# Norm factors as a square root and a reciprocal, sums of squares taken in other places, and three norms of block 1 whose first weight tiles are multiplied without the factor

**Profiler page.** How to read it: one execution, slowest core, us unless ns; L and a number is a source line. 1 busy time by engine, 2 the same in 40 slices (tenths; PEclk the granted TensorE clock), 3 DMA queues, 4 the chain that set the end, 5 groups by cost and what they waited for, 6 DMA issues and landing times.

```text
span 2758.5 us, 39866 instructions
## 1 busy us (share of the span) xinstructions
PE 2653.4 (96%) x16424; PEld 2341.2 (85%) x16424; DVE 1635.0 (59%) x2684; ACT 1146.8 (42%) x1775; POOL 0.3 (0%) x5
## 2 busy tenths in 40 slices
PE   7999899999999999999999999999999999998998
PEld 6999899999989998888874687888888888876998
DVE  6655677656666785556641555556665445576554
ACT  6455544545544453222242533323242322446443
POOL 0000000000000000000000000000000000000000
PEclk9999999999999999999999999999999999999999
DMA  5543477544355763445521024445534445331554
GB/s 180 181 139 115 156 234 225 185 134 160 124 176 182 226 210 129 151 140 160 164 81 61 24 69 130 137 152 158 156 118 150 138 147 170 111 130 55 172 181 129
DMA packets 113908, 402.81 MB, mean 146 GB/s; under 512 B 12352, under 2 KB 15552, under 8 KB 113600
## 3 DMA queue, kind: packets, MB, share of 16 engines
q1 hardware_dynamic: 113728, 400.26, 44.9%
HBM read 399.17 MB, written 1.05 MB: 145 GB/s over the span
## 4 chain that ended last, share of the span: by engine, by line
PE 90%; DVE 4%; ACT 4%; issue 1%; DMA 0%; SPq 0%; DVEq 0%; ACTq 0%
PE psum L558 26%; PE psum L560 26%; PE psum L559 26%; PE psum L905 3%; PE psum L939 2%; ACT L1212 1%; DVE wlo L1577 1%; ACT whi L1145 1%; PE psum L1006 1%; DVE arena L1631 1%; PE psum L980 1%; DVE HLO L1636 1%; PE psum L950 0%; PE psum L962 0%; DVE arena L2135 0%
## 5 line engine op out<-in xcount | busy, mean ns | idle before, releaser
L558 PE MATMUL psum<-HHI,whi 128*128 128x256 f32 (+1 forms) x3560 | 1143.4, 321 | 45.3 <-DVE HLO L1704 17.3
L559 PE MATMUL psum<-HLO,whi 128*128 128x256 f32 (+1 forms) x3560 | 1131.4, 318 | 0.0
L560 PE MATMUL psum<-HHI,wlo 128*128 128x256 f32 (+1 forms) x3560 | 1130.9, 318 | 0.0
L1577 DVE TENSOR_TENSOR wlo<-wring,whi 128x1024 fp32r<-128x1024 f32 x589 | 706.7, 1223 | 364.1 <-ACT whi L1145 361.9
L1145 ACT ACTIVATE whi<-wring 128x1024 fp32r<-128x1024 f32 x589 | 606.1, 1055 | 404.7 <-PE psum L560 388.5
L558 PEld LDWEIGHTS psum<-HHI,whi 128*128 128x128 f32 x3560 | 688.7, 193 | 99.3 <-issue 28.0
L559 PEld LDWEIGHTS psum<-HLO,whi 128*128 128x128 f32 x3560 | 689.0, 194 | 44.0 <-issue 1.4
L560 PEld LDWEIGHTS psum<-HHI,wlo 128*128 128x128 f32 x3560 | 688.4, 193 | 41.8
L558 PE MATMUL psum<-HIDHI,whi 128*128 128x256 f32 (+1 forms) x1122 | 368.9, 329 | 0.0
L559 PE MATMUL psum<-HIDLO,whi 128*128 128x256 f32 (+1 forms) x1122 | 368.1, 328 | 0.0
L560 PE MATMUL psum<-HIDHI,wlo 128*128 128x256 f32 (+1 forms) x1122 | 368.1, 328 | 0.0
(11 more groups left out here) (280 smaller groups left out, 1824.8 us busy)
## 6 DMA issues: line engine op xcount, KB each, us to landing
wring<-ffn_in SPq DMA_DIRECT2D x264, 512.0 KB, 4.2
wring<-mod_w SPq DMA_DIRECT2D x144, 512.0 KB, 4.4
wring<-ffn_out SPq DMA_DIRECT2D x96, 448.0 KB, 3.9
wring<-w_proj SPq DMA_DIRECT2D x66, 512.0 KB, 3.8
wring<-w_gate SPq DMA_DIRECT2D x64, 512.0 KB, 4.2
wring<-ffn_out SPq DMA_DIRECT2D x48, 512.0 KB, 4.3
wring<-w_up SPq DMA_DIRECT2D x20, 512.0 KB, 3.5
wring<-w_out SPq DMA_DIRECT2D x16, 512.0 KB, 3.5
```

The lines of the kernel that those rows point to most:

```text
L558: mm(out_, w[0], a[0], start=start, stop=False)
L559: mm(out_, w[0], a[1], start=False, stop=False)
L560: return mm(out_, w[1], a[0], start=False, stop=stop)
L1577: TTN(wlo[:, i, :], wring[:, raw_slot(tag, k), :], whi[:, i, :].bitcast(F32), ALU.subtract).then_inc(sem("weights_lo"), 1)
```

**Starting point.**

| | before |
|---|---|
| median of 3 runs | 2761.53 us |
| profiled execution | 2760.29 us |
| its span | 2758.5 us |
| PE busy | 2653.4 us (96%) |
| DVE busy | 1635.0 us (59%) |
| ACT busy | 1146.8 us (42%) |
| share of PE in the chain that ended last | 90% |
| mean granted TensorE clock | 0.986 |

**Task.**

```python
def rms_norm(x, g):
    xf = x.astype(jnp.float32)
    y = xf * lax.rsqrt(jnp.mean(xf * xf, axis=-1, keepdims=True) + NORM_EPS)
    return (y * g.astype(jnp.float32)).astype(x.dtype)
...
def swiglu(h, w_in, w_out):
    gate, up = jnp.split(h @ w_in, 2, axis=-1)
    return (jax.nn.silu(gate) * up) @ w_out
...
    # first block (block 1)
    for l in range(DEPTH):                  # DEPTH = 2
        h = rms_norm(x, ln1[l])
        x = x + mixer_block(h, ...)         # 33 projection lots, four branches, gates, merge
        h = rms_norm(x, ln2[l])
        x = x + swiglu(h, w_ffn_in[l], w_ffn_out[l])
```

**Modification.** Every factor is now one square root on ScalarE (`root`, with the table loaded ahead by `root_table`) and one reciprocal in place on VectorE (`invert`). For three norms of block 1 (the first norm of layer 1, the second norm of both layers) the residual tiles times the gain alone are split as they are finished (`raw_hi`, `raw_lo`). TensorE opens the next stage's first three lots with these tiles (`open_raw`) and sums the squares behind the second of the eight tiles. VectorE multiplies what these lots gave by the factor as it leaves PSUM. The fourth lot takes the normed tiles one by one. In the stages with halves three sums of squares move (behind tile 3 instead of 2, into the middle of a lot instead of behind it, and behind lot 13 instead of 12), and splits and squares change places around the factor. The diff, cut to its core; other callers of `rsqrt` call `root` in its place, with `invert` ahead of their first use of the factor on VectorE.

```diff
@@ -351,12 +351,19 @@
         HIDLO1 = sb("HIDLO1", [P, FT, SEQ], F32R, at=arena_at + FT * SEQ)
         S1 = carve([("S", 2, SEQ)], 2 * FT * SEQ)["S"]
 
+
+
+        RAWHI, RAWLO = (sb(name, [P, KT, SEQ], F32R, at=arena_at + m1["end"] + a) for name, a in (("RAWHI", 2048), ("RAWLO", 4096)))
+
         T1, SQ1 = (carve([("b", KT, SEQ)], at)["b"] for at in (m1["end"], m1["end"] + 6144))
...
         def first(tag):
             return tag[0] in ("n1", "n2")
+
+        def raw_open(tag):
+            return first(tag) and tag != ("n1", 0)
 
...
@@ -559,6 +566,22 @@
                 mm(out_, w[0], a[1], start=False, stop=False)
                 return mm(out_, w[1], a[0], start=False, stop=stop)
 
+            def open_raw(tag, keys, norm):
+
+                for j, key in enumerate(keys):
+                    pe.wait_ge(*lo_ready(tag, j))
+                    pe.wait_ge(*bank_free(key))
+                for c in range(KT):
+                    pe.wait_ge(*done("raw_ready", (norm, c)))
+                    for j, key in enumerate(keys):
+                        w = split_blocks(tag, j, KT, P)
+                        last = mm3(bank_of(key)[:, 0:SEQ], (w[0][:, c, :], w[1][:, c, :]), (RAWHI[:, c, :], RAWLO[:, c, :]),
+                                   c == 0, c == KT - 1)
+                        if c == KT - 1:
+                            lot_event(last, tag, j)
+                    if c == 1:
+                        norm_sum(norm, SEQ)
+
...
@@ -589,21 +612,23 @@
                                        (HHI[:, c, seqs(s_)], HLO[:, c, seqs(s_)]), c == 0, c == KT - 1)
                             if s_ == two and c == KT - 1:
                                 lot_event(last, tag, j)
-                        if s_ == one_ and c == 2:
+                        if s_ == one_ and c == 3:
                             half_sum(norm, two)
 
-            def tile3(bank, w, h, n):
+            def tile3(bank, w, h, n, norm=None):
 
                 for c in range(KT):
+                    if norm:
+                        pe.wait_ge(*done("h_ready", (norm, c)))
                     last = mm3(bank[:, 0:n], (w[0][:, c, :], w[1][:, c, :]), (h[0][:, c, 0:n], h[1][:, c, 0:n]), c == 0, c == KT - 1)
                 return last
...
@@ -612,6 +637,12 @@
                 for k in range(first, LOTS[tag]):
                     dense_lot(tag, k, n, h)
 
+            def dense_raw(tag, norm):
+
+                open_raw(tag, [(tag, k) for k in range(3)], norm)
+                for k in range(3, LOTS[tag]):
+                    dense_lot(tag, k, SEQ, h_of(norm), norm if k == 3 else None)
+
...
@@ -641,7 +672,7 @@
                         last = mm3(bank[:, 0:n], (w[0][:, c - a, :], w[1][:, c - a, :]), (hi[:, c, 0:n], lo[:, c, 0:n]),
                                    c == 0, c == FT - 1)
                     lot_event(last, tag_out, k)
-                    if norm == ("b0", 0) and k == 12:
+                    if norm == ("b0", 0) and k == 13:
                         half_sum(norm, 1)
                 if not tail:
...
@@ -657,10 +688,10 @@
                         for c in range(a, b):
                             last = mm3(bank_of(tkey)[:, 0:SEQ], (w[0][:, c - a, :], w[1][:, c - a, :]),
                                        (hi[:, c, seqs(s_)], lo[:, c, seqs(s_)]), c == 0, c == FT - 1)
+                            if s_ and c == 4:
+                                half_sum(norm, 0)
                         if s_:
                             lot_event(last, tag_out, k)
-                            if k % 3 == 0:
-                                half_sum(norm, 0)
                         elif k % 3 == 2:
                             last.then_inc(*mark("filled", ("half", tag_out, KT - 1)))
...
@@ -1027,12 +1062,12 @@
                         for c in range(KT):
                             last = mm3(bank_of(("mlao", k, s_))[:, 0:SEQ], (w[0][:, c, :], w[1][:, c, :]),
                                        (HHI[:, c, seqs(s_)], HLO[:, c, seqs(s_)]), c == 0, c == KT - 1)
+                            if (s_, k, c) == (1, 5, 4):
+                                half_sum(("b2", 0), 0)
                         if s_ == 0:
                             last.then_inc(*mark("filled", ("half", "mlao", k)))
                         else:
                             lot_event(last, "mlao", k)
-                            if k == 5:
-                                half_sum(("b2", 0), 0)
 
...
@@ -1110,13 +1145,13 @@
             pe.wait_ge(*done("const_loaded", 0))
             pe.wait_ge(*done("par_loaded", 0))
             for l in range(DEPTH):
-                norm_sum(("n1", l), SEQ)
+                if not l:
+                    norm_sum(("n1", l), SEQ)
                 project(l)
                 gla_pe(l)
                 ret_pe(l)
                 ssd_pe(l)
                 merge_pe(l)
-                norm_sum(("n2", l), SEQ)
                 ffn(f"ffi{l}", f"ffo{l}", ("n2", l), SEQ, ("b0", 0) if l else ("n1", 1))
             for l in range(DEPTH):
...
@@ -1136,6 +1171,11 @@
             def square(tag, n, t):
                 A(sq_of(tag)[:, t, 0:n], X[:, t, 0:n], ACT.Square).then_inc(*mark("squares", (tag, t)))
 
+            def raw_hi(tag, t):
+                if raw_open(tag):
+                    name = {"n1": "ln1", "n2": "ln2"}[tag[0]]
+                    A(RAWHI[:, t, :], X[:, t, 0:SEQ], ACT.Identity, bias=cst("zero"), scale=col(name, tag[1], t)).then_inc(*mark("raw_hi", (tag, t)))
+
...
@@ -1149,15 +1189,15 @@
                 if ahead(tag, k):
                     split(*ahead(tag, k))
 
-            def logarithm_table():
-
-                A(SPARE[:, 0:1], one, ACT.Ln)
+            def root_table():
+
+                A(SPARE[:, 0:1], one, ACT.Sqrt)
 
             def square_half(tag, s_, t):
                 A(sq_of(tag)[:, t, seqs(s_)], X[:, t, seqs(s_)], ACT.Square).then_inc(*mark("squares", (tag, s_, t)))
...
@@ -1171,24 +1211,25 @@
                 for t in tiles_:
                     act.wait_ge(*done("half_ready", (tag, t)))
                     square_half(norm, 0, t)
-                split_ahead(tag, lots_[0])
                 half_factor(norm, 0)
                 half_hi(norm, 0, range(2), l, n3)
+                split_ahead(tag, lots_[0])
                 for t in tiles_[:-1]:
                     act.wait_ge(*done("x_ready", (tag, t)))
                     square_half(norm, 1, t)
                 half_hi(norm, 0, range(2, 3), l, n3)
                 act.wait_ge(*done("x_ready", (tag, tiles_[-1])))
                 square_half(norm, 1, tiles_[-1])
-                half_hi(norm, 0, range(3, KT), l, n3)
+                half_hi(norm, 0, range(3, KT - 1), l, n3)
                 half_factor(norm, 1)
+                half_hi(norm, 0, range(KT - 1, KT), l, n3)
                 half_hi(norm, 1, range(KT), l, n3)
                 for k in lots_[1:]:
                     split_ahead(tag, k)
...
                         split_ahead(tag, k)
                     act.wait_ge(*done("x_ready", (tag, k)))
                     square(norm, n, k)
+                    raw_hi(norm, k)
                 if tail:
...
-            def rsqrt(out_, bank_key, n, count, name, key):
+            def root(out_, bank_key, n, count, name, key):
 
                 act.wait_ge(*done("filled", bank_key))
-                bank = bank_of(bank_key)
-                out_ = flat(out_)
-
-                A(out_, bank[:, 0:n], ACT.Ln, bias=eps, scale=1.0 / count).then_inc(*freed(bank_key))
-                act.wait_ge(*done("free", bank_key))
-                A(out_, out_, ACT.Exp, scale=-0.5).then_inc(*mark(name, key))
+                A(flat(out_), bank_of(bank_key)[:, 0:n], ACT.Sqrt, bias=eps, scale=1.0 / count).then_inc(*freed(bank_key, name, key))
 
...
                 for j in range(FT):
                     k, slot = 2 * j + 1, j % 2
-                    act.wait_ge(*lot_done(tag_in, k))
-                    A(S_[:, slot, 0:n], bank_of((tag_in, k))[:, 0:n], ACT.Silu).then_inc(*freed((tag_in, k), "silu", (tag, j)))
-                    split_ahead(tag_in, k - 1)
+                    if raw_open(tag) and k < 3:
+                        split_ahead(tag_in, k - 1)
+                        act.wait_ge(*done("gate_scaled", (tag, j)))
+                        A(S_[:, slot, :], S_[:, slot, :], ACT.Silu).then_inc(*mark("silu_in_place", (tag, j)))
+                    else:
+                        act.wait_ge(*lot_done(tag_in, k))
+                        A(S_[:, slot, 0:n], bank_of((tag_in, k))[:, 0:n], ACT.Silu).then_inc(*freed((tag_in, k), "silu", (tag, j)))
+                    if not (raw_open(tag) and k < 3):
+                        split_ahead(tag_in, k - 1)
                     split_ahead(tag_in, k)
                     act.wait_ge(*done("hid_t", (tag, j)))
                     A(hi[:, j, 0:n], S_[:, slot, 0:n], ACT.Copy).then_inc(*mark("hid_hi", (tag, j)))
-                logarithm_table()
+                root_table()
```

(110 more changed lines are left out.)

7 lines of the change are left out of this document (4 added, 3 removed).

**Effect.** About level: a run takes 0.21% less time than it did.

The changed kernel takes 2755.67 us (median of 17 runs, 2752.79 to 2762.24), the kernel before 2761.98 us (17 runs). The ratio is 0.9979, interval 0.9972 to 0.9985, so the change saves 0.21%, 6.3 us. The forecast was 2737 us, and the range ended at 2752.

A forecast was written before the change was run, and what follows sets the result against it. The prediction took TensorE to bound the kernel, standing still around norms. It summed 20 + 6 + 3 - 5 to about 25 us saved, so 2737 us, range 2719 to 2752.

The forecast's parts named there:

- The openings: At three norms of block 1, starting on raw tiles gains 8.4 us each, less 1 to 2 us each: 20 us gained.
- the reciprocals' price: Wide reciprocals on VectorE may take several passes, given over half; 5 us taken off as the mean of both cases.
- hold up weight splits: Among the attention heads, a several-pass 1024-wide reciprocal delays weight splits, where TensorE already waits up to 2.4 us.
- Table load and Exp leave every chain: The table load of 1.28 us and the Exp drop out of the chain of every factor.
- the term for the halves: At the five openings by halves, which wait 13.8 us, this and the earlier sums give 4 to 8 us.
- The other term: At the kernel's start, end and last full norm, 2 to 4 us gained, entered as 3 in the sum.
- The way to the other side: Many-pass reciprocals delay splits or tiles by 1 to 2 us, opened lots stall: about 2768 us; chance of slower 0.03.

**Why the prediction was wrong.**

The forecast was 2737 us (2719 to 2752), and the kernel took 2755.67. It saves 6.3 us instead of 25, because the square roots and reciprocals in place of Ln and Exp cost 18.3 us net and so take back nearly all that three norms of block 1 gain by opening the next stage without the factor.

**The openings.** The prediction gave 8.4 us (a stand of 6.0 us, and 2.4 us for products at half clock behind it) to each of three norms of block 1, where the next stage starts on tiles without the factor, and left 1 to 2 us at each: 20 us. That step held. With the three openings undone the kernel took 2776.26 us against 2755.67, 20.6 us. At the first norm of layer 1 TensorE no longer stands 6.0 us and then multiplies at half clock: in 518 to 545 us the granted clock is 1.00 instead of 0.87. About 1.5 us come back at each, as forecast, because the fourth new lot's split stands on VectorE behind the normed tiles.

**The step that failed: the reciprocals' price.** The prediction took off 5 us as the mean of a cheap and a dear reciprocal, from a row that was one element wide (156 ns) and so showed nothing of the price of an element. A wide one takes 6.2 ns per element, 1.75 us for 256, 3.35 for 512 and 6.55 for 1024, where a sum of two tiles takes 1.04 ns per element. The cost of the roots and reciprocals, less what they win, was 18.3 us and not 5. The Trainium skill, page "VectorE: DVE Perf Modes", section "First, the fixed hardware budget", describes the reciprocal as an iterative division with a repeat count of 8. These rows show 6.0 times the price of a plain operation (6.2 / 1.04), which fits a repeated operation but not that count, and the measurement decides.

**The main cause of the outcome.** With all factors by Ln and Exp again, and openings and moved sums kept, the kernel took 2737.36 us, 18.3 us less than the changed kernel. Of this 11.8 us are the one 128 x 1024 factor of the attention heads in each layer of block 1: with that alone undone the kernel took 2743.85 us, and with its reciprocal alone left out, so that the square root itself multiplies, 2741.88 us. In the kernel before, with nothing else changed, the same root and reciprocal cost 8.5 us (2769.51 us). The reciprocal occupies VectorE for 6.55 us, and both the heads' keys and queries and the next weight lot's split queue behind it. TensorE stands 3.0 us and then multiplies at half clock: in 57 to 75 us the granted clock was 0.77 instead of 1.00 and 85 products were made instead of 125. So a stand of 3 us cost 7.8 us in layer 0 and 5.5 us in layer 1. The prediction had counted this surcharge of the lower clock at the openings, and had not applied it to its own cost.

**How the 1024-wide reciprocal hurts.** The prediction said that it would hold up weight splits. That was right as far as it went, and shown: with the heads' scores moved two lots later the kernel took 2756.71 us, no less, and the waits for splits grew from 10.9 to 19.7 us. The prediction left out the nearer victim, the scores themselves.

**Table load and Exp leave every chain.** The prediction counted 4 to 8 us for the five openings by halves in the stages of 512 tokens, from this and the earlier sums, and 2 to 4 us for the start, the end and the last full norm. On a chain, a reciprocal of 256 elements (1.75 us) takes as long as table load and Exp together did (1.28 + 0.42 us). The roots win at the second halves, where the kernel before had a table load of 1.28 us ahead of the Ln as well. The waits at the openings by halves fell by 4.5 us (13.8 to 9.3), and with Ln and Exp and the moved sums they are 13.9 us. The waits for the sums of one half (6.3 us) are gone in both, so they went with the moved sums and what moved around them. By the times of the same product before and after, the stretches of block 2 with these openings are 3.9 and 4.6 us shorter, so the term for the halves was about right.

The other term, 3 us in the sum, did not come: the products of the start come no earlier (0.5 us later), the wait at the last full norm is no shorter (4.4 us, before 4.0), and from the last product to the end it is 11.2 us in both kernels. In the latent attention the changed kernel loses 4.2 us, where with all factors by Ln and Exp it loses 0.7 us; 3.4 us of the difference are one 512-wide reciprocal ahead of its query products (7.5 us instead of 4.1 from the sum of squares to the next product).

**The sum.** The four terms, 20 + 6 + 3 - 5, add up to 24 us and not to about 25, which changes nothing here.

**The way to the other side.** The prediction put 2768 us on reciprocals that delay splits and tiles everywhere while the opened lots stall on VectorE too. The reciprocals did cost that much: with them but without the openings the kernel took 2776 us. The opened lots did not stall, and the 20.6 us that they save kept the time under that of the kernel before.

The roots outside the heads cost about 8 us in block 1 by two traces: 1.2 us at the start, and 3.3 and 3.5 us among the branches of the two layers. Of the latter, 2.9 us are TensorE's longer stands ahead of the retention's scores (3.7 us against 0.8); the rest was not taken apart.

**What to carry to other kernels.**

A factor in front of a matrix product can be taken out of it, and the first lots can run on what is there without it; this paid 6.9 us per norm here, with one multiplication by the factor for each lot opened so. When an operation is moved to another engine, price it at the width it will have, since a row one element wide shows nothing of the price of an element, and ask what stands behind it in that engine's order: everything that feeds TensorE from VectorE waits too. A stand of TensorE that is long enough to lower its clock costs more than its length, here 8.4 us for 6.0 (2.4 us of it products at half clock) and 5.5 to 7.8 us for 3.0, whether a change removes it or makes it.

**What the runs showed of the hardware that was not expected.**

- A float32 reciprocal on VectorE takes 1749, 3352 and 6546 ns for 128 x 256, 512 and 1024: 6.2 ns per element, six times a plain operation on two inputs.
- Ln followed by Exp can load a table before each. With all factors by Ln and Exp the groups show it (busy us, mean ns of one, idle before):

```profile
L1254 ACT ACT_TABLE_LOAD x28 | 35.9, 1283 | 0.5
...
L1252 ACT ACT_TABLE_LOAD x15 | 19.2, 1283 | 0.3
```

  L1254 is the Exp, L1252 the Ln: a load ahead of each of the 28 Exps and of 15 of the 28 Lns. The Trainium skill, page "ScalarE: Activation LUTs", section "Table sets: the hidden batching unit", says that one set has both, so that a single load serves; the measurement differs here, 28 and 15 loads for 28 factors. Even so, Ln and Exp with a load of 1283 ns between them were the cheaper way where a 512-wide or 1024-wide reciprocal stood on TensorE's way. In the changed kernel ScalarE is busy for 1108.0 us and VectorE for 1713.8 us.
